# Two gathered rows behind the dense norms, four behind block 1's norm, one gate load on another queue, two gate products earlier

**Trace summary.** How to read it: one execution, slowest core, us unless ns; L and a number is a source line. 1 busy time by engine, 2 the same in 40 slices (tenths; PEclk the granted TensorE clock), 3 DMA queues, 4 the chain that set the end, 5 groups by cost and what they waited for, 6 DMA issues and landing times.

```text
span 3157.1 us, 26906 instructions
## 1 busy us (share of the span) xinstructions
PE 3079.1 (98%) x10342; PEld 1881.6 (60%) x10342; DVE 2064.3 (65%) x3085; ACT 366.8 (12%) x652; POOL 705.9 (22%) x553
## 2 busy tenths in 40 slices
PE   8999999999999899999997999999999999999998
PEld 5444444444446577778883445885448874468743
DVE  5364642442788788989986866655566665655686
ACT  1223212311102102112210000000000000000000
POOL 0000000000332233332334332222222232222240
PEclk9999999999999999999998999999999999999999
DMA  7222221066797798999999999999999999999995
GB/s 279 73 74 74 82 73 60 37 244 239 303 421 317 288 399 352 421 375 391 378 367 408 376 422 421 421 418 416 419 421 421 418 418 416 422 421 421 418 409 231
DMA packets 151655, 1023.44 MB, mean 324 GB/s; under 512 B 16368, under 2 KB 21616, under 8 KB 35568
## 3 DMA queue, kind: packets, MB, share of 16 engines
q0 software_dynamic: 78800, 559.97, 43.4%
q1 hardware_dynamic: 72736, 461.86, 37.2%
HBM read 1000.79 MB, written 20.97 MB: 324 GB/s over the span
## 4 chain that ended last, share of the span: by engine, by line
DMA 37%; PE 37%; DVE 19%; issue 5%; ACT 1%; POOL 1%; DVEq 0%; SPq 0%; ACTq 0%; POOLq 0%
DMA arena<-peer_v,arena 34%; PE ps L734 11%; DVE arena L1947 7%; PE ps L902 6%; PE ps L1178 4%; PE ps L1004 4%; DVE arena L1988 2%; DMA arena<-peer_u,arena 2%; PE ps L928 2%; DVE arena L1936 2%; PE ps L805 1%; DVE arena L1874 1%; DVE arena L1985 1%; DVE arena L1871 1%; ACT arena L1242 1%
## 5 line engine op out<-in xcount | busy, mean ns | idle before, releaser
L1151 PE MATMUL ps<-arena 128*128 128x256 f32 x4096 | 893.0, 379 | 1.7 <-DMA arena<-peer_ut 1.3
L1178 PE MATMUL ps<-arena 128*128 128x512 f32 x1984 | 856.8, 594 | 23.8 <-DMA arena<-peer_vt 16.3
L1151 PEld LDWEIGHTS ps<-arena 128*128 128x128 f32 x4096 | 774.5, 190 | 110.1 <-DMA arena<-peer_ut 3.2
L1947 DVE SCALAR_TENSOR_TENSOR arena<-arena 128x2048 f32<-128x2048 f32 x256 | 601.7, 2350 | 295.6 <-DMA arena<-peer_v,arena 223.7
L1936 DVE CUSTOM_DVE_ANT_0 arena<-arena 128x2048 f32<-128x2048 f32 x256 | 586.1, 2290 | 272.7 <-DMA arena<-peer_u,arena 270.2
L1178 PEld LDWEIGHTS ps<-arena 128*128 128x128 f32 x1984 | 378.2, 191 | 500.0 <-issue 473.1
L646 POOL DMA_INDIRECT arena<-peer_u,arena x256 | 345.4, 1349 | 1043.0 <-DVE arena L1936 859.3
L661 POOL DMA_INDIRECT arena<-peer_v,arena x256 | 337.0, 1317 | 703.6 <-DVE arena L1947 679.1
L734 PE MATMUL ps<-arena 128*128 128x512 f32 x800 | 345.2, 592 | 1.1 <-ACT arena L1242 1.1
L734 PEld LDWEIGHTS ps<-arena 128*128 128x128 f32 x800 | 151.9, 190 | 192.2 <-issue 192.2
L1242 ACT ACTIVATE arena<-ps 128x512 f32<-128x512 f32 (+2 forms) x247 | 143.8, 614 | 792.3 <-PE ps L734 112.2
(11 more groups left out here) (186 smaller groups left out, 1833.3 us busy)
## 6 DMA issues: line engine op xcount, KB each, us to landing
arena<-peer_ut SPq DMA_DIRECT2D x128, 1024.0 KB
arena<-peer_vt SPq DMA_DIRECT2D x128, 1024.0 KB
arena<-w_row SPq DMA_DIRECT2D x52, 1024.0 KB
arena<-w_mix SPq DMA_DIRECT2D x40, 1024.0 KB
arena<-w_once SPq DMA_DIRECT2D x74, 512.0 KB, 3.5
arena<-w_feat SPq DMA_DIRECT2D x20, 1024.0 KB
dense_gates<-arena SPq DMA_DIRECT2D x8, 2048.0 KB
arena<-dense_gates POOLq DMA_DIRECT2D x11, 1024.0 KB, 24.0
```

Of the source, the lines that this page charges most:

```text
L1151: last = pe.matmul(ps[:, (e // 2) % 4, (e % 2) * DT:(e % 2 + 1) * DT], w[:, kt * P:(kt + 1) * P], XTD[:, kt * DT:(kt + 1) * DT], start=(kt ...
L1178: last = pe.matmul(bank(4 + (c % 2) * 2 + tb), G[:, t * DT + tb * P:t * DT + (tb + 1) * P], w[:, i * 512:(i + 1) * 512], start=(t == 0), s ...
L1947: dve.scalar_tensor_tensor(out=acc, in0=VB[e], scalar=AV[r // 4 % 2][:, r % 4:r % 4 + 1], in1=acc, op0=ALU.mult, op1=ALU.add).then_inc(v_f ...
```

**Timings so far.**

| what | before |
| --- | --- |
| median of 3 runs (lowest to highest) | 3160.26 us (3158.94 to 3163.99) |
| the profiled execution, its span | 3159.0 us, 3157.1 us |
| PE busy | 3079.1 us, 98% |
| DVE busy | 2064.3 us, 65% |
| ACT busy, POOL busy | 366.8 us, 705.9 us |
| bytes moved, mean rate | 1023.44 MB, 324 GB/s |

**Reference program.**

```python
x = layer_norm(DN_ALPHA * x + mix(x))
x = layer_norm(DN_ALPHA * x + memory_cross_attention(x, mem))      # "x2": the second norm
s1, s2 = ...                          # 128 + 128 key scores for each of 8 heads
top_s, idx = the best 16 of 16384 experts for each head and token   # the "route"
gate = softmax(top_s)
act = gelu(einsum('thkd,td->thk', take(peer_u, idx), x)) * gate     # 128 experts a token
x = layer_norm(DN_ALPHA * x + einsum('thk,thkd->td', act, take(peer_v, idx)))
```

**Modification.** Two of the rows that VectorE ran between the fourth route's keys and the adds of the dense memory attention (`d.wo`) run behind the two dense second norms. Behind block 1's second norm there are four rows and not two, so `HALVES_BEFORE` is 38 and two fewer rows are left for the tiles. ScalarE's Gelus for rows move with them. The load of gate table 4 goes from SyncE's queue to GpSimd's, behind gathered row 81. `weigh(2)` stands one position earlier, and the last `weigh` of the last group three positions earlier.

```diff
-HALVES_BEFORE = 37
+HALVES_BEFORE = 38
 def weigh_pos(q):
     if q < TILES[0] // 8:
-        return (0, 0, 4, 5, 8)[q]
+        return (0, 0, 3, 5, 8)[q]
...
-    return start + 12 + 8 * i if 8 * i + 8 < TILES[g] else start + TILES[g]
+    return start + 12 + 8 * i if 8 * i + 8 < TILES[g] else start + TILES[g] - (3 if g == 3 else 0)
...
+GATES_AFTER[4] = 2 * HALVES_BEFORE + 2 * (weigh_pos(2) - 1) + 1
...
-GELU_AT = [16 * k for k in range(1, 4)]
+GELU_AT = [16 * k + 8 for k in range(4)]
...
-                if p == TILES[0] + 8:
-                    load_gates(4)          # SyncE
...
-                    for q in range(5, NK // 8):
+                    for q in range(4, NK // 8):     # GpSimd
                         if GATES_AFTER[q] == 4 * j + s:
                             load_gates(q)
...
             did(evict(OTD, two_banks(4)), "d.pv")
-            gelu_rows()
             gate_exps(3)
             queries(1)
             d_turned("x2T", 0)
             queries_turned(1)
             d_turned("x2T", 1)
+            gelu_rows()
             exps("b1.max", PR, 6, 0, "b1.exp")
...
             def weigh(q, i):
                 dve.wait_ge(gl_done, 4 * q + 4)
-                if q < 5:
+                if q < 4:
                     dve.wait_ge(wd_in[q % 2], 16 * (q // 2 + 1))
...
             best_keys(3, "b0.key3")
-            some_rows(2)
             for c in QUAD:
                 for tb in range(DB):
                     add_memory(2 + tb, c, (c % 2) * 2 + tb, f"d.wo{c}", f"d.wo{c}.{tb}")
...
             layer_norm(3, "d.wo3.1", GAIN_G, GAIN_B, "d.x2_1")
+            some_rows(2)
             gates(3, 0, 3)
...
             layer_norm(1, "b1.wo3", GAIN_G, GAIN_B, "b1.x2")
-            some_rows(2)
+            some_rows(4)
             d_gates(4)
```

More of the change, by code:

```diff
@@ L1541, in _ @@
             gate_exps(5)
+            gelu_rows()
             d_pq(3)
             d_keys(3, 0)
+            gate_exps(6)
             gelu_rows()
-            gate_exps(6)
             d_keys(3, 1)
             gelu_dense(0, 0)
-            gelu_rows()
             gate_exps(7)
             pq(1, 0)
+            gelu_rows()
             gelu_dense(0, 2)
@@ L1993, in weigh @@
                 dve.wait_ge(gl_done, 4 * q + 4)
-                if q < 5:
+                if q < 4:
                     dve.wait_ge(wd_in[q % 2], 16 * (q // 2 + 1))
                 else:
-                    dve.wait_ge(wd_in_late[q % 2], 16 * ((q - 5) // 2 + 1))
+                    dve.wait_ge(wd_in_late[q % 2], 16 * (q // 2 - 1))
                 g = G[:, i * 8 * DT:(i + 1) * 8 * DT].rearrange("p (e g t) -> p e g t", e=8, t=TG)
```

**Estimate beforehand.** The prediction took TensorE, 98% busy, as the bound, with DMA engines also full from the first V tiles. 3160 less 9 to 10 for the last stall, less about 3 from the first two, gave 3147 us, range 3128 to 3159.

**Outcome.** New time over old: 1.0028, so close to no change.

The changed kernel takes 3169.91 us (median of 8 runs, 3167.84 to 3172.09) against 3160.82 us before (8 runs, 3155.93 to 3164.47): a ratio of 1.0028, 95% interval 1.0019 to 1.0038. It is slower by about 9 us. The profiled execution took 3169.88 us with a span of 3167.8 us.

What follows compares the result with a forecast made beforehand.

Steps and rivals of the forecast that it cites:

- the size of the delay: Before `weigh(4)`: two extra rows, 9 us of VectorE, partly absorbed in idle time before 1400 us; TensorE resumes near 1727 to 1732 us.
- The 7.4 us wait for the last `weigh`: TensorE's stall for the last `weigh`: three positions earlier is about 20 us earlier, so it goes, with some 2 us of lowered clock.
- The fewer rows among the tiles: In the full DMA stretch: fewer rows let them end about 10 us sooner, so the tail follows TensorE.
- The 16.3 us wait for a V tile: TensorE's V tiles, held by SyncE's queue: the new queue removes the block, but the gain turns into a wait for `weigh(4)`.
- The 7.1 us stall at the `d.wo` adds: TensorE's `d.wo` products: it goes with about 2 us of lowered clock, some 8 us gained, mostly becoming a wait for `weigh(4)`.
- The 3 us that the sum gave to this stall and the one for the V tile: In the total: about 3 us less, left over from TensorE's first two stalls, at `d.wo` and the V tile.
- The side named for slower: Two more rows delay the routes and `weigh(4)` by their full 9 us and the last stall stays: 3169 us, chance 0.08.

**Why the prediction was wrong.**

**The main cause.** The two more rows behind block 1's second norm, and the Gelu that came late for the pair behind them, made VectorE 17.4 us late before the tiles (`weigh(0)` at 1652.0 us, not 1634.6), and that lateness passed whole to `weigh(4)`, for which TensorE waits (it ends at 1748.4 us, not 1730.1). Behind that point the kernel gained 7.5 us, from the earlier last `weigh`. With two rows behind that norm instead of four, and the Gelus from there on as before, the same kernel took 3151.8 us, not 3169.9.

**The step that failed** was the size of the delay: "two extra rows (9 us of VectorE, partly absorbed in its idle time before 1400 us) push it back", with TensorE resuming near 1727 to 1732 us. I let a few us of the 9 through, and the sum has no term of its own for them; 18.2 came through, and TensorE resumed at 1748.4 us. The sum lacked three things.

- The rows. Behind route 4, the first dense one, VectorE was 12.9 us late: 9.0 for two rows at 4.48 us, and 3.9 that had grown before them, mostly on waits for gathers (from 1060 to 1240 us VectorE waited 8.9 us for rows of peer_u and peer_v, 3.1 before). Its own idle time did absorb most of that: with the Gelu out of the way it was 6.2 us late behind route 5 and 1.9 us behind the last dense route, at 1407 us.
- The Gelu. I named it nowhere in the sum. ScalarE runs one Gelu for four rows; with four rows behind the norm, the pair in the middle of route 5 already needs the next one. On ScalarE that Gelu stood behind evictions that wait for TensorE; its input was ready at 1174.3 us and it ran at 1193.2, and VectorE waited 9.7 us. Before, VectorE reached the end of route 5 first and waited 6.8 us for a gate exponential there, idle time of the kind that the prediction counted on; that wait went, and 12.9 + 9.7 - 6.8 is 15.8, where 15.7 us were measured behind route 5. The Gelu moved ahead of those evictions, with nothing else changed, put `weigh(0)` at 1642.2 us and the time at 3162.8 us: 9.8 of the 17.4 us, and 7 us of the time. The other 11 us went only when the two rows were taken back as well. The Trainium skill (TensorE: Matmul & The Clock Gate, "Architectural detail: the array is 16× 32×32, not 1× 128×128") says that ScalarE and VectorE take their queues strictly in order. The Gelu, which ran 19 us behind its input, agrees.
- The way back through TensorE. At 1279 us TensorE waited 14.8 us for an eviction that stood on ScalarE behind a gate exponential, which waited for the late VectorE. By 1416 us VectorE had made up part of its lateness (10.9 us were left). Then it needed work of TensorE, which was 17.8 us late by that time; VectorE waited 5.4 us for it and was 17.4 us late at `weigh(0)`. With the Gelu moved, 1.9 us grew to 7.6 us in the same way. This link is read from the traces; no run cut it cleanly.

**TensorE's new stalls are a link of that chain, and not its start.** With block 1's expert queries and their transposed forms evicted ahead of the exponentials, the 14.8 us stall went, but the time did not come back: VectorE waited 6.7 us for gathered rows instead and was 19.1 us late behind the last dense route, TensorE waited 14.3 us for its gates at 1411 us, `weigh(4)` ended at 1752.8 us, and the kernel took 3173.1 us. Whether the same order would pay once the Gelu is moved too is open.

**What was right.**

- The 7.4 us wait for the last `weigh`: the prediction took 9 to 10 us for it and its lowered clock. Three positions earlier, alone on the kernel before, it gave 8.3 us (3153.4 against 3161.7 us). The fewer rows among the tiles, which were to help the tail, show no gain: behind `weigh(4)` the changed kernel took 1419.4 us, and the kernel before with the early last `weigh` alone 1418.6 us.
- The 16.3 us wait for a V tile, which SyncE's queue caused by holding tiles behind table 4: the prediction said that it would turn into a wait for `weigh(4)`. Table 4 on GpSimd's queue, with `weigh(2)` one position earlier and nothing else, made it 18.9 us of waits for `weigh` and left the time at 3163.9 us, against 3161.3 us before, ratio 1.0009 (0.9999 to 1.0018). From `weigh(0)` to the end of `weigh(4)` all eight kernels that were run took 94 to 98 us with the DMA engines full (405 to 409 GB/s), whichever queue loaded the table.
- The 7.1 us stall at the `d.wo` adds went and TensorE was 9.9 us ahead at 1071 us, as forecast with 8. It lost most of it at once, 1.8 us being left at 1133 us, because ScalarE's Gelu for the rows stood ahead of an eviction (a 6.1 us wait) and TensorE's clock was lowered behind the wait (0.57 of full speed from 1106 to 1112 us). The 3 us that the sum gave to this stall and the one for the V tile do not show: the changed kernel with two rows again took 3151.8 us, and the kernel before with nothing but the early last `weigh` 3153.4 us, the same within their spread.

**The side named for slower** gave 3169 us, near the measured 3169.9, but by luck: its sum was 9 us of delay with the last stall kept. It was 18 us of delay with the last stall gone.

**What to carry to other kernels.**

Before work is added to an engine that looks partly idle, ask what ends each of its idle times and whether that will still come at the same point of its program: here a pair of rows moved the place where VectorE needs ScalarE's Gelu, and a 6.8 us wait that could have absorbed rows became a 9.7 us wait at another place. An engine that paces a full stretch through one late product should be followed from product to product (here the routes, `weigh(0)`, `weigh(4)`, the end), since the stalls of the engine that waits for it can be moved about without a gain in time. But lateness can also come back through that engine: here VectorE was 10.9 us late at 1416 us and 17.4 us at `weigh(0)`, so each point of the chain has to be compared. A change of several parts is worth splitting: one line of this one, alone, was worth 8 us, and the sum of all was a loss of 9.

**What the runs showed of the hardware.**

TensorE's stalls cost more than their waits. After the 16.3 us wait of before, its granted clock was at the lower of its two levels, 1.2 GHz, in the window from 1700 to 1710 us (the clock is the column before the last two):

```profile
1700.00:1710.00 10.00, 3.05 (x4) 1.50 (x5) 4.71 (x4) 1.49 (x2) 1.88 (x2) 0.50 1.01 422
```

In the changed kernel two shorter waits of 8.2 and 10.9 us stand there instead; the 32 matmuls between them took 15.9 us, where 64 of the same shape take 27.6 us at the end of the kernel, so about 2 us went to the lowered clock behind the first wait (granted 0.79 of full speed from 1721 to 1732 us). Split in two, the stall was not cheaper: 19.1 us of waits against 16.3 us, and the clock was lowered again behind the second (0.51 from 1748 to 1753 us).

In the window from 1700 to 1710 us of before the DMA engines moved 422 GB/s, and 405 to 409 GB/s from the first V tile to `weigh(4)` in all kernels. With table 4 on the new queue, a wait for a V tile became waits for `weigh`, which stands behind gathered rows, and the time did not fall: with the engines full, tiles and rows did not both come sooner. The Trainium skill (DMA: Bandwidth & Descriptors, "Where 436 GB/s comes from") puts the ceiling of the ports at 435 GB/s. The 422 GB/s of the window lie close below it.
